# A routed mixture of experts in fixed 128-row rounds: room for 212 slots of 32 rows instead of 179

## The chip, the cores and the metric

The kernel runs on one core of one Trainium2 chip. The metric is device time in microseconds, the median of several executions. All arithmetic is in 32-bit floats.

## The reference, cut to what matters

One encoder layer is applied to 512 + 256 = 768 tokens of width 1024: layer norm, an input projection to 8192 columns, a gMLP branch, a bidirectional HGRN2 recurrence, an output projection and a second layer norm. Then follows the part that this case is about, a routed mixture of experts:

```python
scores = jax.nn.sigmoid((xt @ w_router).astype(f32))     # 768 x 64
...                                                      # grouped choice of TOP_K = 6 of N_EXPERTS = 64
w = w / w.sum(-1, keepdims=True) * ROUTED_SCALE
...
hb = jax.nn.silu(xb @ w_e_gate[e]) * (xb @ w_e_up[e])    # 1024 -> 256, for the rows of expert e
return (hb @ w_e_down[e]).astype(f32) * g[:, None]       # 256 -> 1024
...
x = layer_norm(ALPHA * x + moe(x))                       # with one shared expert added
```

768 tokens with 6 experts each give 4608 rows of routed work, 72 an expert on average. How many rows each expert gets is known only when the kernel runs.

## The kernel before

Until about 1175 us the kernel does all that comes ahead of the routed experts. While it does so, VectorE and TensorE work out a plan. The experts are ranked by their number of rows, largest first. `rooms()` says, when the program is built, how many units of 32 rows (`UNIT`) the expert of each rank is given, and `ranks_in_turn()` says in which order the ranks are worked through (`TURN`): four small ones, then large, small and middle ones mixed, and rank 0, the largest, last. `STARTS[j]` is the first unit of the j-th expert in turn. The units stand one behind the other, four to a round of 128 rows, so that there are `NR` rounds; `first_round(j)` and `last_round(j)` are those in which expert j's units lie. Rows of an expert that do not fit its room go into rest blocks of 128 rows behind the rounds, worked by a loop whose count `nrest` is found at run time; rank 0 has a small room, and its other rows go there.

`NREST` is the largest number of rest blocks that can be; the tables have `NCOL = NR + NREST + 1` columns. A table (`tbldi`, `tblti`) holds for every slot the token's row, or a number out of bounds where the slot is empty; both indirect transfers of a round carry a bounds check with `oob_is_err=False`.

A round t is made of these steps, and TensorE's program is unrolled over the rounds:

- GpSimd gathers 128 token rows of `x2_dram` into `xg` (L1794, four rounds ahead, with a wait for TensorE), and scatters the 128 finished rows of the round before to `y_dram` (L1800).
- `gathered_turn(t)` (L1007): eight transposes on TensorE, evicted by ScalarE to `xT` (L1259).
- `up(t)` (L1020): for each of eight chunks and each piece of `pieces(t)` one matmul with the tokens as weights and the expert's 512 gate and up columns moving. A piece (j, o, w) is expert j's rows o to o + w of the round; w is the number of array columns in use. It waits for `s_wgu`, the expert's gate and up weights.
- ScalarE's silu (L1266), VectorE's product (L1735), `hidden_turn(t)` (L1031), ScalarE's eviction (L1273).
- `down(t - 1)` (L1046) is put between `up(t)` and `hidden_turn(t)`: four matmuls for each piece, into `pB`, evicted with the row's gate by ScalarE (L1280).

TensorE's order is thus `up(t)`, `down(t-1)`, `hidden_turn(t)`, `gathered_turn(t+2)`, `up(t+1)`.

The experts' weights (gate, up and down, three transfers of 1024 KB) live in six buffers: expert j uses number j % 6 (`rA`, `ew`, `rEF`, `rCD` twice, `rB`). SyncE's queue loads them: the gate and up weights of expert j + 6 as soon as `up` of expert j's last round is done, the down weights as soon as its `down` is done (L565, L569). All waits of that queue stand in the order of the rounds.

Behind the last round come the rest blocks (L1066, L1073, L1080), then each tile's six routed rows are read back, added on TensorE (L1102), GpSimd and VectorE, normalised and stored.

Of the kernel before, what the change touches and what calls it, by code (L numbers as in the profile page):

```python
# [48 lines left out]
UNIT = 32  # L49
UNITS = P // UNIT  # L50


def rooms():

    return [1] + [4] * 10 + [3] * 32 + [2] * 21


def ranks_in_turn():
# [5 lines left out]


ROOMS = rooms()
TURN = ranks_in_turn()
STARTS = [sum(ROOMS[r] for r in TURN[:j]) for j in range(E + 1)]
# [81 lines left out]

def pieces(t):

    spans = []
    for j in range(E):
        a = max(STARTS[j], t * UNITS) - t * UNITS
        z = min(STARTS[j + 1], (t + 1) * UNITS) - t * UNITS
        if a < z:
            spans.append((j, a, z))
    whole = [z for _, _, z in spans] == [UNITS]
    step = UNITS if whole else 2 if all(a % 2 == z % 2 == 0 for _, a, z in spans) else 1  # L160
    return [(j, o * UNIT, step * UNIT) for j, a, z in spans for o in range(a, z, step)]


class Chain:
# [17 lines left out]
def build(nc, d):  # L182
    with ExitStack() as ctx:
# [454 lines left out]
        def _(pe):  # L638
# [371 lines left out]
            def up(t):  # L1010

                n = t % 2
                pe.wait_ge(xt_ready, t + 1)
                if t >= 2:
                    pe.wait_ge(h_ready, t - 1)
                for j, _, _ in pieces(t):
                    pe.wait_ge(s_wgu[j % NB], 32 * (j // NB + 1))
                for c in range(KC):
                    for j, o, w in pieces(t):
                        last = mm(gu[n][o:o + w, :], xT[n][:, c, o:o + w],  # L1020
                                  at(gate_up_home(j % NB)[0], gate_up_home(j % NB)[1] + c * F, [[2 * D, 2], [1, F]]),
                                  start=(c == 0), stop=(c == KC - 1))
                last.then_inc(gu_filled, 1)
# [12 lines left out]
            def down(t):  # L1036
                n = t % 2
                pe.wait_ge(ht_ready, t + 1)
                if t >= 1:
                    pe.wait_ge(y_ready, t)  # L1040
                for j, _, _ in pieces(t):
                    pe.wait_ge(s_wd[j % NB], 16 * (j // NB + 1))
                for m in range(2):
                    for k in range(2):
                        for j, o, w in pieces(t):
                            last = mm(pB[o:o + w, m * 512:(m + 1) * 512], hT[n][:, k, o:o + w],  # L1046
                                      wd[j % NB][:, k, m * 512:(m + 1) * 512], start=(k == 0), stop=(k == 1))
                last.then_inc(y_filled, 1)
# [811 lines left out]
```

## Time and profile before

| | |
|---|---|
| median of three executions | 1848.39 us (1846.36 to 1848.59) |
| profiled execution, its own time | 1846.36 us |
| profiled execution, its span | 1844.1 us |
| TensorE busy, whole span | 1739.5 us, 94% |
| mean granted TensorE clock | 0.981 of full speed |
| rounds of routed experts | about 1193.6 to 1758.2 us |

The span runs from the first to the last instruction of the profiled execution; 2.26 us of its time lie outside it. "Busy" of an engine is the time in which it had an instruction at work; ends of matmuls are modelled, so that a wait behind a matmul can be shorter in the rows than it was. Start times of instructions are the firmer ground. The granted clock is given as a share of full speed.

### The profile page before, as it was taken

What the parts mean: (1) busy time and instruction counts of PE and PEld (TensorE: products, weight loads), DVE (VectorE), ACT (ScalarE), POOL (GpSimd) and SP (SyncE); (2) the same over time, 40 slices, a digit from 0 to 9 for tenths busy, and PEclk for the clock granted to TensorE, in tenths of its full rate; (3) what the DMA queues carried; (4) which work ended last, traced back from release to release, by engine and by line L of the source; (5) the groups of instructions that cost most, each with busy time, mean ns of one, the idle gap of its engine ahead of it and who ended that gap; (6) DMA issues with size and microseconds to landing.
All of it is one profiled execution on the core that took longest, in us unless ns stands there. A gap on an engine that the chain in (4) does not pass through costs nothing.

```text
span 1844.1 us, 20293 instructions
## 1 busy us (share of the span) xinstructions
PE 1739.5 (94%) x7961; PEld 894.8 (49%) x7961; DVE 651.7 (35%) x1000; ACT 300.9 (16%) x439; POOL 131.8 (7%) x143
## 2 busy tenths in 40 slices
PE   6999999999999999999999998799999899899966
PEld 3444456666666655556555554433333333333322
DVE  5011028988888874100112668300000000000018
ACT  1111111111111111112000230022222122121210
POOL 0000000000000000000000002311111111111112
PEclk9999999999999999999999999899999899999988
DMA  6114110111011001111117002899999999999757
GB/s 222 45 46 160 46 34 24 34 34 32 24 34 34 12 1 45 49 53 34 52 51 280 35 23 93 346 369 417 416 417 414 412 412 411 407 411 401 316 215 312
DMA packets 122662, 330.80 MB, mean 179 GB/s; under 512 B 9536, under 2 KB 65888, under 8 KB 104416
## 3 DMA queue, kind: packets, MB, share of 16 engines
q1 hardware_dynamic: 109200, 292.06, 40.9%
q0 software_dynamic: 13392, 37.77, 5.2%
q8 instruction: 49, 0.80, 0.2%
q14 instruction: 21, 0.17, 0.0%
HBM read 307.24 MB, written 33.55 MB: 185 GB/s over the span
## 4 chain that ended last, share of the span: by engine, by line
PE 73%; DVE 10%; SPq 8%; DMA 7%; issue 2%; ACT 1%; DVEq 0%; POOLq 0%; POOL 0%; ACTq 0%
PE pA L1020 11%; PE pg L667 11%; PE pg L694 10%; PE pg L817 9%; SPq L565 5%; PE pB L1046 5%; PE pB L848 4%; DMA rCD<-w_e_up 4%; PE pB L895 2%; PE pA L895 2%; PE pA L840 2%; PE pg L707 2%; PE pB L750 2%; SPq L569 2%; PE pX L908 2%
## 5 line engine op out<-in xcount | busy, mean ns | idle before, releaser
L694 PE MATMUL pg<-rA,hw 128*128 128x384 f32 x768 | 259.6, 486 | 0.7 <-ACT aTr L1154 0.7
L1735 DVE TENSOR_TENSOR rows<-rows,pA 128x256 f32<-128x256 f32 x45 | 18.9, 421 | 552.2 <-ACT rows L1266 552.2
L667 PE MATMUL pg<-rEF,rA 128*128 128x512 f32 x448 | 195.5, 598 | 3.1 <-ACT rCD L1133 3.1
L694 PEld LDWEIGHTS pg<-rA,hw 128*128 128x128 f32 x768 | 140.6, 190 | 84.1 <-ACT aTr L1154 0.9
L817 PE MATMUL pg<-rA,hw 128*128 128x384 f32 x512 | 165.3, 486 | 0.0
L1020 PE MATMUL pA<-rCD,aTr 128*32 128x512 f32 (+1 forms) x704 | 158.8, 604 | 0.3 <-DMA rB<-w_e_up 0.3
L667 PEld LDWEIGHTS pg<-rEF,rA 128*128 128x128 f32 x448 | 85.8, 192 | 110.1 <-issue 110.1
L817 PEld LDWEIGHTS pg<-rA,hw 128*128 128x128 f32 x512 | 97.2, 190 | 67.6
L1020 PE MATMUL pA<-rA,aTr 128*32 128x512 f32 (+2 forms) x384 | 126.8, 618 | 1.1 <-ACT aTr L1259 1.1
L1020 PE MATMUL pA<-rB,aTr 128*32 128x512 f32 (+1 forms) x368 | 112.1, 612 | 13.8 <-DMA rA<-w_e_up 11.7
L1020 PE MATMUL pA<-rEF,aTr 128*32 128x512 f32 (+1 forms) x368 | 109.3, 604 | 5.5 <-DMA rCD<-w_e_up 5.5
L1020 PE MATMUL pA<-ew,aTr 128*32 128x512 f32 (+2 forms) x352 | 108.3, 601 | 1.6 <-DMA rCD<-w_e_up 1.6
L848 PE MATMUL pB<-rB,hw 128*128 128x384 f32 x256 | 83.9, 486 | 0.0
L1046 PE MATMUL pB<-rCD,rows 128*32 128x512 f32 (+1 forms) x352 | 79.8, 595 | 0.0
L1778 POOL MEMSET hw<- 128x1024 f32 x2 | 1.8, 952 | 984.9 <-PE pB L848 984.9
L1020 PEld LDWEIGHTS pA<-rCD,aTr 128*32 128x32 f32 (+1 forms) x704 | 43.3, 118 | 55.0 <-issue 53.5
L1147 ACT ACTIVATE rEF<-pg 128x384 f32<-128x384 f32 x48 | 23.5, 490 | 283.5 <-PE pg L694 283.5
L1266 ACT ACTIVATE rows<-pA 128x256 f32<-128x256 f32 x45 | 17.2, 383 | 300.7 <-PE pA L1020 300.7
L848 PEld LDWEIGHTS pB<-rB,hw 128*128 128x128 f32 x256 | 48.6, 190 | 33.9
L1046 PE MATMUL pB<-rA,rows 128*32 128x512 f32 (+2 forms) x192 | 61.6, 595 | 0.0
L1007 PE MATMUL pg<-con,hw 128*128 128x128 f32 x368 | 50.3, 281 | 11.9 <-DMA hw<-x_dram,rows 10.7
L1525 DVE TENSOR_TENSOR ew<-pA,rEF 128x768 f32<-128x768 f32 x8 | 7.7, 958 | 141.3 <-PE pA L840 141.3
(304 smaller groups left out, 2362.8 us busy)
## 6 DMA issues: line engine op xcount, KB each, us to landing
rCD<-w_e_gate SPq DMA_DIRECT2D x22, 1024.0 KB
rCD<-w_e_up SPq DMA_DIRECT2D x22, 1024.0 KB
rCD<-w_e_down SPq DMA_DIRECT2D x22, 1024.0 KB
hw<-w_in SPq DMA_DIRECT2D x40, 512.0 KB, 4.1
rA<-w_e_gate SPq DMA_DIRECT2D x11, 1024.0 KB
rA<-w_e_up SPq DMA_DIRECT2D x11, 1024.0 KB
rA<-w_e_down SPq DMA_DIRECT2D x11, 1024.0 KB
ew<-w_e_gate SPq DMA_DIRECT2D x11, 1024.0 KB
```

The source lines that it names most:

```text
L565: sp.dma_start(slabs(gate_up[n][:, m * 2 * D:(m + 1) * 2 * D], KC), src[bass.ds(e, 1), :, :, :].rearrange("e p c n -> (e p) c n")).then_in ...
L569: sp.dma_start(wd[n], wd_d[bass.ds(e, 1), :, :, :].rearrange("e p j n -> (e p) j n")).then_inc(s_wd[n], 16)
L667: last = mm(big_bank(fill), x1T[:, c, i * P:(i + 1) * P], strip[n % 2][:, c, :], start=(c == 0), stop=(c == KC - 1))
L694: last = mm(pg[:, n * 512:n * 512 + HALF], hw3[m][:, c, :], x1T[:, c, n * HALF:(n + 1) * HALF], start=(c == 0), stop=(c == KC - 1))
L707: last = mm(pg[:, (i % 2) * 512:(i % 2) * 512 + 512], x1T[:, c, i * P:(i + 1) * P], g_strip[c // 4][:, c % 4, :], start=(c == 0), stop=(c ...
L750: last = mm(buf[:, o:o + P], kt[:, i * P:(i + 1) * P], qt[:, i * P:(i + 1) * P], start=True, stop=True)
L817: last = mm(pg[:, n * 512:n * 512 + HALF], hw3[m][:, c, :], x1T[:, c, n * HALF:(n + 1) * HALF], start=(c == 0), stop=(c == KC - 1))
L848: last = mm(pB[:, n * 512:n * 512 + HALF], hw3[1][:, c, :], rT[:, c, n * HALF:(n + 1) * HALF], start=(c == 0), stop=(c == KC - 1))
L895: last = mm(pair[i % 2][:, n * 512:(n + 1) * 512], mT[:, c, i * P:(i + 1) * P], wo_sb[:, c, n * 512:(n + 1) * 512], start=(c == 0), stop=( ...
L1007: last = tr(pg[:, c * P:(c + 1) * P], xg[t % 2][:, c:D:KC], ident)
L1020: last = mm(gu[n][o:o + w, :], xT[n][:, c, o:o + w], at(gate_up_home(j % NB)[0], gate_up_home(j % NB)[1] + c * F, [[2 * D, 2], [1, F]]), s ...
L1046: last = mm(pB[o:o + w, m * 512:(m + 1) * 512], hT[n][:, k, o:o + w], wd[j % NB][:, k, m * 512:(m + 1) * 512], start=(k == 0), stop=(k == 1))
```

## The change

The rooms by rank were 1 unit for rank 0, 4 for ranks 1 to 10, 3 for ranks 11 to 42 and 2 for the other 21. They become 2 units for rank 0, 4 for ranks 1 to 42 and 2 for the other 21. The order of the ranks stays. The sum of the units goes from 1 + 40 + 96 + 42 = 179 to 2 + 168 + 42 = 212, so `NR` from 45 to 53; `NREST` goes from 54 to 46, `NCOL` stays at 100.

`pieces(t)` is rewritten: before, one step (128, 64 or 32 rows) was chosen for the whole round, the largest that suits all experts in it; now each expert's share is cut by itself, into 4 units if it fills the round, else 2 where it starts on an even unit, else 1.

```diff
 def rooms():
 
-    return [1] + [4] * 10 + [3] * 32 + [2] * 21
+    return [2] + [4] * 42 + [2] * 21
...
 def pieces(t):
 
-    spans = []
+    out = []
     for j in range(E):
         a = max(STARTS[j], t * UNITS) - t * UNITS
         z = min(STARTS[j + 1], (t + 1) * UNITS) - t * UNITS
-        if a < z:
-            spans.append((j, a, z))
-    whole = [z for _, _, z in spans] == [UNITS]
-    step = UNITS if whole else 2 if all(a % 2 == z % 2 == 0 for _, a, z in spans) else 1
-    return [(j, o * UNIT, step * UNIT) for j, a, z in spans for o in range(a, z, step)]
+        while a < z:
+            n = 4 if a == 0 and z == 4 else 2 if a % 2 == 0 and z - a >= 2 else 1
+            out.append((j, a * UNIT, n * UNIT))
+            a += n
+    return out
```

Worked out from these lines, before and after:

| | before | after |
|---|---|---|
| rounds of one piece of 128 rows | 3 | 21 |
| rounds of two pieces of 64 | 17 | 32 |
| rounds of pieces of 32 (four, in the last round three) | 25 | 0 |
| rounds | 45 | 53 |
| pieces | 136 | 85 |
| experts begun in a round, mean | 64/45 = 1.42 | 64/53 = 1.21 |

## Rows read from the trace of the kernel before

**Rows 1.** The page: busy time of the engines, and GB/s in 40 slices.
```profile
span 1844.1 us, 20293 instructions
PE 1739.5 (94%) x7961; PEld 894.8 (49%) x7961; DVE 651.7 (35%) x1000; ACT 300.9 (16%) x439; POOL 131.8 (7%) x143
...
GB/s 222 45 46 160 46 34 24 34 34 32 24 34 34 12 1 45 49 53 34 52 51 280 35 23 93 346 369 417 416 417 414 412 412 411 407 411 401 316 215 312
```

**Rows 2.** Stretches: us, busy by engine, then clock, DMA share, GB/s.
```profile
1203.60:1320.80 117.20, 117.20 (x929) 43.22 (x932) 4.21 (x10) 26.78 (x40) 19.22 (x19) 1.00 1.01 413
1320.80:1435.20 114.40, 106.12 (x738) 39.55 (x738) 3.79 (x9) 25.23 (x38) 20.24 (x20) 0.98 1.02 416
...
1193.60:1758.20 564.60, 540.15 (x3708) 199.56 (x3707) 18.95 (x45) 119.98 (x179) 88.00 (x87) 0.98 0.98 397
```

**Rows 3.** ScalarE in order of time: the silu of single rounds (start, us).
```profile
1210.67 0.38 ACT L1266 ACTIVATE rows<-pA 128x256 f32<-128x256 f32 x1 [6.00 <-PE pA L1020]
1222.38 0.38 ACT L1266 ACTIVATE rows<-pA 128x256 f32<-128x256 f32 x1 [5.98 <-PE pA L1020]
1234.23 0.38 ACT L1266 ACTIVATE rows<-pA 128x256 f32<-128x256 f32 x1 [5.98 <-PE pA L1020]
1245.76 0.38 ACT L1266 ACTIVATE rows<-pA 128x256 f32<-128x256 f32 x1 [5.79 <-PE pA L1020]
1257.63 0.38 ACT L1266 ACTIVATE rows<-pA 128x256 f32<-128x256 f32 x1 [5.97 <-PE pA L1020]
...
1304.45 0.38 ACT L1266 ACTIVATE rows<-pA 128x256 f32<-128x256 f32 x1 [5.96 <-PE pA L1020]
1316.14 0.38 ACT L1266 ACTIVATE rows<-pA 128x256 f32<-128x256 f32 x1 [5.96 <-PE pA L1020]
...
1351.23 0.38 ACT L1266 ACTIVATE rows<-pA 128x256 f32<-128x256 f32 x1 [5.96 <-PE pA L1020]
1362.99 0.38 ACT L1266 ACTIVATE rows<-pA 128x256 f32<-128x256 f32 x1 [5.84 <-PE pA L1020]
...
1398.53 0.38 ACT L1266 ACTIVATE rows<-pA 128x256 f32<-128x256 f32 x1 [5.98 <-PE pA L1020]
...
1422.89 0.38 ACT L1266 ACTIVATE rows<-pA 128x256 f32<-128x256 f32 x1 [5.97 <-PE pA L1020]
1445.08 0.38 ACT L1266 ACTIVATE rows<-pA 128x256 f32<-128x256 f32 x1 [16.32 <-PE pA L1020]
...
1749.69 0.38 ACT L1266 ACTIVATE rows<-pA 128x256 f32<-128x256 f32 x1 [5.96 <-PE pA L1020]
```

**Rows 4.** TensorE's waits, 1193 to 1759 us: total, times, longest.
```profile
PE pA L1020 <- DMA rA<-w_e_up: 11.7, 2, 7.6
PE pA L1020 <- DMA rCD<-w_e_up: 7.2, 4, 2.4
```

**Rows 5.** DMA: a queue (packets, MB, share) and issues of a line.
```profile
q0 software_dynamic: 13392, 37.77, 5.2%
...
rA<-w_e_gate SPq DMA_DIRECT2D x11, 1024.0 KB
```

**Rows 6.** The chain that ended last (start, us): `up` of rounds 1, 2, 4, a `down`.
```profile
1203.61 7.02 PE pA L1020 x32
1210.62 3.43 PE pB L1046 x16
1215.31 7.00 PE pA L1020 x64
...
1238.85 6.87 PE pA L1020 x16
```

**Rows 7.** TensorE in order of time: the last slot table products.
```profile
1173.53 4.22 PE L961 MATMUL pg<-rCD 128*128 128x200 f32 x24
```

**Rows 8.** The chain that ended last: the rest block.
```profile
1758.21 7.08 PE pA L1066 x16
...
1767.39 5.38 PE pB L1080 x8
```

## The prediction

> **What bounds the kernel now.** I began with the page: TensorE is busy for 94% of the span, and the DMA rate is low until about two thirds of it and then stays at 401 to 417 GB/s for ten slices [rows 1]. So there are two kernels in one: a first part that TensorE sets alone, and the rounds of the routed experts, in which both TensorE and the transfers are near full. The change touches only the second.
>
> The busy times by stretch show how near the two are to each other there [rows 2]. In the first 117 us of full rounds TensorE is busy all the time at clock 1.00, with the DMA engines full as well at 413 GB/s. In the next stretch TensorE falls to 106.12 of 114.40 us while the DMA engines stay full at 416 GB/s. That looks as if the store of six preloaded experts were used up, after which the weights are late now and then. The waits say what TensorE then waits for: the up weights of the next expert, in single waits of up to 7.6 us [rows 4].
>
> How many rounds wait, and how long, I read from start times, since ends of matmuls are modelled. Each round has one silu, whose start follows `up(t)` [rows 3]. There are 45 of them (45 rounds); the first shown here is that of round 1, at 1210.67, the last that of round 44, at 1749.69: 539.02 us for 43 steps. 34 of the steps are between 11.53 and 11.87 us, together 400.66 us, mean 11.78; they are TensorE's own pace. The other 9 are 12.16 to 22.19 us (the largest is 1422.89 to 1445.08), together 138.36 us. Above 9 x 11.78 = 106.0 us that is 32.3 us of waiting for weights, in all of the stage. No step before round 18 is among them: up to 1398.53 (round 17) the rounds run at TensorE's pace.
>
> So the rounds cost 45 x 11.78 us of TensorE and some 32 us of late weights. TensorE's order has no slack in it: a step of 11.70 us is `up` 7.00, `down` 3.43 [rows 6] and two sets of transposes, the 1.27 left, one behind the other.
>
> **Is a round cheaper if its pieces are larger?** This is the point on which the sign hangs. `up` of round 1 (two pieces of 64, 32 records) takes 7.02 us in the chain, that of round 2 (four of 32, 64 records) 7.00, that of round 4 (one of 128, 16 records) 6.87 [rows 6]. Narrow pieces run beside each other in the array, so that a round costs the same however it is cut; 0.13 us of a whole round's 6.87 is the most there is to gain. The steps say the same: 1304.45 to 1316.14, among rounds of 32s alone, 11.69 us; the two steps around whole round 4 (1234.23, 1245.76, 1257.63) are 11.53 and 11.87, mean 11.70 [rows 3]. A switch between neighbours of 32 and of 64 shows as 11.85 (1222.38 to 1234.23), one from 128 to 64 as 11.76 (1351.23 to 1362.99). So one step is 11.70 with like neighbours, plus 0.15 where `up` and the `down` ahead of it are cut into 32s and 64s, plus 0.06 for 128 and 64.
>
> The Trainium skill, "TensorEngine Tiling (Array Packing)", Key Properties, says that a change of the tiling mode drains TensorE. The trace agrees with some 0.15 us, 11.85 against 11.70. If each border between 128 and 64 cost that as well, in both directions, the changed kernel would have 18 such borders of 0.15, 2.7 us in place of the 0.5 that I take below.
>
> **The change part by part.**
>
> 1. Rounds added. 45 become 53. All are unrolled and run in full, filled or not, since a round's products take as long for empty rows. The changed kernel has no piece of 32, and 9 runs of whole rounds (round 2, 7 and 8, 13 and 14, and so on to 48 to 50). From silu 1 to silu 52 there are 51 steps: 51 x 11.70 = 596.7, plus 9 x 0.06 = 0.5, together 597.2 us. Bounds: by the mean of the steps without a wait, 51 x 11.78 = 600.8; by the shortest single step, 11.53, 588.0. I take 597.2 because the rows of rounds of like form are what the changed kernel is made of.
>
> 2. Waits for weights removed. The bytes stay. The 64 experts and one rest block are 65 x 3 x 1024 KB = 204.5 MB; the indirect queue moved 37.77 MB [rows 5], and 4608 rows x 4096 bytes, once in and once out, are 37.75 MB: only real rows move, empty slots cost none, so eight more rounds add none. That is 3.146 + 37.75/64 = 3.74 MB an expert, at the 412 GB/s or so of the full stretches 9.07 us. TensorE asked for an expert every 45/64 x 11.78 = 8.28 us, faster than that, and used up the store. It will ask every 53/64 x 11.71 = 9.70 us, slower than it can be supplied. The store lasts through the start too: no room shrinks, so each expert is asked for in the same round as before or a later one, and before, rounds up to 17 did not wait. The dense parts behind that, four rounds of 64s that begin five experts, give 4 x 11.7 / 5 = 9.36 us an expert, still above 9.07. The time between the release of a buffer and its next use is 3 or 4 whole rounds nearly everywhere (2 at the first expert), 35 us and more for 3.74 MB, where it was 3 or 2. I take no wait. Its upper bound is what there is now, 32.3 us; the lower is 0.
>
> 3. Fewer pieces, 136 to 85: 51 x 12 products less. They lay beside others in the array and cost nothing: `up` takes 7.00 us with 64 records and 7.02 with 32 [rows 6]. Without that cover they would cost at most what a whole round gains, 0.13 us, in 18 rounds more, 2.3 us of gain; the lower bound of item 1 holds it.
>
> 4. The indirect transfers: eight more gathers and scatters. GpSimd is busy 88.0 of 564.6 us [rows 2], about 2 us a round of 11.7; it is hidden by TensorE's round. ScalarE with 119.98 us and VectorE with 18.95 us have the same cover.
>
> 5. The plan ahead of the rounds. `NCOL` stays 100, the table products stay at 200 columns [rows 7], and VectorE's work has the same shapes, so that the rounds begin when they do now. Cost 0.
>
> 6. The rest blocks. One ran: L1066 shows 16 records, eight products in two passes, and L1080 8 [rows 8]. So now nothing overflows outside rank 0, and rank 0 has at most 32 + 128 rows. With larger rooms nothing else can overflow, and rank 0 has at least the mean of 72 rows, over its 64: again exactly one block. Behind the last silu everything stays: 1749.69 to 1844.1, 94.4 us. The rest block's weights are asked for behind expert 58's last round, 48 of 53, where it was 41 of 45: a round more of time. Cost 0.
>
> **Sum.** 597.2 - 539.0 = +58.2 us, made of eight steps more (93.6 at 11.70), less 32.3 of waits, less 3 of cheaper steps (43 x (11.78 - 11.71)). The profiled execution would have 1846.36 + 58.2 = 1904.6 us, with a span of 1902.3. It is 2.0 us under the median of the runs shown; against that median the time is 1848.39 + 58.2 = 1906.6. I say 1906.
>
> **The rivals.**
>
> A, "the transfers set the stage anyway". The bytes do not change and the DMA engines are full, so the time would stay at 1848. For it speaks the DMA share of 1.01 to 1.02 [rows 2]. Against it: for 51 steps to fit into 539.0 us a step must be 10.57 us, and no step is under 11.53. TensorE alone is over it. Chance 0.02.
>
> B, "larger pieces make the round faster": the other side. It leaves no round in 32s, 25 before, and takes their drains away. It decides from a step of 10.57 us on; at 10.4, say, 51 steps are 530.4 us, 8.6 less than now, 1840 us. For it: half of the steps now carry 0.15 for switches. Against it: 6.87 against 7.00 us for `up` of a whole round, and the mean of 11.70 around whole rounds. Chance 0.02.
>
> C, "the waits stay": if weights are late again, by bursts or because transfers run into gathers, the 32.3 us come on top in part or in whole: up to 1939 us, at half of it 1923. For it: the DMA engines are full at 413 GB/s in the first stretch, with the store at its largest. Against it the 9.70 us asked for against 9.07 supplied. Chance 0.08.
>
> D, forecast: TensorE's pace for 53 rounds, no waits. 1906 us. Chance 0.88, and its own range is the two bounds of item 1, 588.0 and 600.8, so 1897 to 1910; with scatter 1899 to 1912.
>
> **How the numbers follow.** About 0.2% is what a measurement of this kernel can tell from no change. Slower by over 0.2%: D and C, 0.96. Within 0.2%: A, 0.02. Faster: B, 0.02. The range begins at 1899 and reaches towards half of C's waits at 1917, since that is where an error of the supply would put it.
>
> **What would show it.** The 53 silus should stand 11.70 to 11.8 us apart with no step over 12.2; silu 1 at about 1210.7 and the last near 1808. TensorE's waits on w_e_up should be gone, and SyncE's issues out of the chain that ended last. The DMA rate in the stage should fall from 397 to about 397 x 564.6 / 622.8 = 360 GB/s, and the indirect queue should move 37.8 MB as before. The granted clock should be 1.00 in the rounds. A step above 12 with a wait on w_e_up would speak for C; a step under 11.5 for B. I would be wrong as well if more than one rest block ran, some 15 us each (from 1758.21 to 1767.39 + 5.38 [rows 8]) and 3 MB of weights, or if the start of the rounds moved.

## The result, and the profile after

The changed kernel takes 1904.09 us (median of four, 1901.08 to 1906.15), the kernel before 1847.38 us in the executions beside it (four, 1842.89 to 1848.59). The ratio is 1.031, with a 95% interval of 1.0288 to 1.0333: 56.7 us slower. The forecast was 1906 us, 58.2 us slower, in a range of 1899 to 1917. The profiled execution took 1900.44 us, with a span of 1898.6.

The page of the kernel after, first: busy times, granted clock, GB/s, the indirect queue, and who holds the chain that ended last.

```profile
span 1898.6 us, 18081 instructions
...
PE 1816.5 (96%) x6817; PEld 954.7 (50%) x6817; DVE 655.2 (35%) x1008; ACT 322.4 (17%) x471; POOL 148.0 (8%) x159
...
PEclk9999999999999999999999999999999999999988
...
GB/s 215 45 44 191 8 33 34 34 33 22 33 33 33 1 21 46 55 33 56 50 223 87 34 1 325 367 413 390 385 381 363 398 353 376 389 379 360 212 195 316
...
q0 software_dynamic: 15696, 37.77, 5.0%
...
PE 87%; DVE 9%; DMA 1%; issue 1%; ACT 1%; DVEq 0%; SPq 0%; POOLq 0%; POOL 0%; ACTq 0%
```

Against [rows 1], TensorE has 1144 records fewer and 77 us more of busy time. The DMA rate in the stage no longer stands at 401 to 417 GB/s but between 353 and 413. SyncE's queue and the weights have left the chain; nearly all of it is TensorE. In the kernel before the chain was held by:

```profile
PE 73%; DVE 10%; SPq 8%; DMA 7%; issue 2%; ACT 1%; DVEq 0%; POOLq 0%; POOL 0%; ACTq 0%
```

The indirect queue moved 37.77 MB, as in [rows 5].

The stretches answer to [rows 2] (us, busy by engine, clock, DMA share, GB/s):

```profile
1203.60:1320.80 117.20, 117.20 (x512) 48.13 (x510) 4.21 (x10) 27.09 (x41) 19.24 (x20) 1.00 1.00 405
1320.80:1435.20 114.40, 114.40 (x458) 48.61 (x455) 4.20 (x10) 24.90 (x38) 20.23 (x20) 1.00 0.98 383
1193.60:1811.00 617.40, 615.34 (x2556) 258.91 (x2554) 22.30 (x53) 141.00 (x211) 104.20 (x103) 1.00 0.93 362
```

TensorE is now busy in all of the second stretch as well, where it was 106.12 of 114.40 us, and the rate over the stage is 362 GB/s. These are all waits that its rows hold from 1193 to 1812 us, no weights among them; they answer to [rows 4]:

```profile
PE pB L1046 <- ACT rows L1273: 1.1, 1, 1.1
PE pX L1031 <- DVE rows L1735: 0.9, 1, 0.9
```

The silus of rounds 1, 19, 20 and 52, for [rows 3]:

```profile
1210.22 0.38 ACT L1266 ACTIVATE rows<-pA 128x256 f32<-128x256 f32 x1 [6.00 <-PE pA L1020]
...
1420.41 0.38 ACT L1266 ACTIVATE rows<-pA 128x256 f32<-128x256 f32 x1 [5.82 <-PE pA L1020]
1431.82 0.38 ACT L1266 ACTIVATE rows<-pA 128x256 f32<-128x256 f32 x1 [5.68 <-PE pA L1020]
...
1804.30 0.38 ACT L1266 ACTIVATE rows<-pA 128x256 f32<-128x256 f32 x1 [5.83 <-PE pA L1020]
```

From the first to the last of them there are 51 steps in 594.08 us, 11.65 each, none above 11.87 us; before, 43 steps took 539.02. That is 55.1 us more, and the spans differ by 54.5. Round 1 starts within 0.5 us of where it did, and what follows the last silu takes 94.3 us, before 94.4. So the whole change lies between two silus, as the prediction had it.

One thing is new in these steps: from round 19 to round 20 it is 11.41 us, where rounds 18, 19 and 20 are all whole, shorter than any step before. I sorted the steps of both traces by how often the width of the pieces (128, 64 or 32; transposes are 128) changes along TensorE's order in one step, `up(t-1)`, `down(t-2)`, transposes, `up(t)`:

| changes in a step | before, steps without a wait | after |
|---|---|---|
| 0 | | 11.41 (4 steps) |
| 1 | 11.53 (2) | 11.56 (16) |
| 2 | 11.71 (11) | 11.73 (29) |
| 3 | 11.85 (20) | 11.87 (1) |

One line fits both: 11.40 us plus 0.155 for each change, within 0.07 us everywhere (the table has the steps from round 3 on). It was fitted after the result; the runs below that change rooms or cut were forecast with it.

The chain shows the same where a whole round stands alone between 64s and where whole rounds follow each other (start, us), rounds 2 and 50 with their neighbours:

```profile
1214.87 6.87 PE pA L1020 x16
1221.74 3.58 PE pB L1046 x16
1225.32 0.37 PE pX L1031 x2
1225.69 0.89 PE pg L1007 x8
1226.58 7.02 PE pA L1020 x32
1233.60 3.63 PE pB L1046 x8
...
1774.07 6.87 PE pA L1020 x16
1780.93 3.43 PE pB L1046 x8
1784.37 0.22 PE pX L1031 x2
1784.59 0.89 PE pg L1007 x8
1785.48 7.02 PE pA L1020 x32
```

A change of width adds some 0.15 to 0.2 us to whichever piece stands behind it. `down` takes 3.58 us (in 64s) or 3.63 (whole) behind an `up` of another width, and 3.43 behind its own in both cases. The two transposes of `hidden_turn` (L1031) take 0.37 us behind a `down` in 64s and 0.22 behind a whole one. So a whole `up` of 6.87 us against 7.02 is not a cheaper piece: it stands behind transposes of its own width.

### The profile page after: what moved, and what is told of

It is laid out like the page before. It is cut to its first block, busy times and chain, and to the rows that moved or that the text cites. A ratio compares the mean times of both kernels' runs of the same rounds, so it can differ in the third digit from the quotient of the medians.

```text
span 1898.6 us, 18081 instructions
## 1 busy us (share of the span) xinstructions
PE 1816.5 (96%) x6817; PEld 954.7 (50%) x6817; DVE 655.2 (35%) x1008; ACT 322.4 (17%) x471; POOL 148.0 (8%) x159
## 3 DMA queue, kind: packets, MB, share of 16 engines
q0 software_dynamic: 15696, 37.77, 5.0%
## 4 chain that ended last, share of the span: by engine, by line
PE 87%; DVE 9%; DMA 1%; issue 1%; ACT 1%; DVEq 0%; SPq 0%; POOLq 0%; POOL 0%; ACTq 0%
PE pA L1020 19%; PE pg L667 10%; PE pB L1046 10%; PE pg L694 9%; PE pg L817 9%; PE pB L848 4%; PE pg L1007 3%; PE pB L895 2%; PE pA L895 2%; PE pA L840 2%; PE pg L707 2%; PE pB L750 2%; PE pX L908 1%; PE pA L787 1%; PE pA L750 1%
## 5 line engine op out<-in xcount | busy, mean ns | idle before, releaser
L1020 PE MATMUL pA<-rCD,aTr 128*64 128x512 f32 (+1 forms) x416 | 155.4, 594 | 0.0
L1020 PE MATMUL pA<-ew,aTr 128*64 128x512 f32 (+1 forms) x256 | 113.9, 598 | 0.0
L1020 PE MATMUL pA<-rEF,aTr 128*64 128x512 f32 (+1 forms) x256 | 113.2, 595 | 0.0
L1020 PE MATMUL pA<-rA,aTr 128*64 128x512 f32 (+1 forms) x240 | 106.8, 598 | 0.0
L1020 PE MATMUL pA<-rB,aTr 128*64 128x512 f32 (+1 forms) x192 | 84.7, 594 | 0.0
L1020 PEld LDWEIGHTS pA<-rCD,aTr 128*64 128x64 f32 (+1 forms) x416 | 53.6, 153 | 55.6 <-issue 54.8
L1046 PE MATMUL pB<-rCD,rows 128*64 128x512 f32 (+1 forms) x208 | 79.8, 596 | 0.0
L1007 PE MATMUL pg<-con,hw 128*128 128x128 f32 x432 | 58.7, 280 | 11.6 <-DMA hw<-x_dram,rows 10.4
L1259 ACT ACTIVATE aTr<-pg 128x1024 f32<-128x1024 f32 x54 | 55.4, 1025 | 27.5 <-PE pg L1007 27.5
L1007 PEld LDWEIGHTS pg<-con,hw 128*128 128x128 f32 x432 | 53.5, 192 | 12.3 <-DMA hw<-x_dram,rows 12.3
```

The source lines that it names most:

```text
L1007: last = tr(pg[:, c * P:(c + 1) * P], xg[t % 2][:, c:D:KC], ident)
L1020: last = mm(gu[n][o:o + w, :], xT[n][:, c, o:o + w], at(gate_up_home(j % NB)[0], gate_up_home(j % NB)[1] + c * F, [[2 * D, 2], [1, F]]), s ...
L1259: fn(xT[t % 2], slabs(pg[:, :], KC), ACT.Copy).then_inc(xt_ready, 1)
```

## The experiments

All ratios are to the kernel before, in executions beside the kernel's own, with 95% intervals; that kernel's median in the three groups was 1846.44, 1846.71 and 1846.16 us. Only the cut of the pieces, the rooms, the order or the amount loaded is changed, never a wait.

**Less to load, old rooms.** From the seventh expert on, half of the down weights, one sixth of the expert's bytes, is not loaded. The products stay and run on old numbers, so this kernel does not compute the layer.

```diff
-            def load_down(e, n):
-                sp.dma_start(wd[n], wd_d[bass.ds(e, 1), :, :, :]...
+            def load_down(e, n, full=False):
+                c = D if full else D // 2
+                sp.dma_start(wd[n][:, :, 0:c], wd_d[bass.ds(e, 1), :, :, 0:c]...
...
-                load_down(e, j)
+                load_down(e, j, True)
```

> The kernel before, 45 rounds, but from the seventh expert on (and for the rest block) only the first 512 of the 1024 columns of the down weights are loaded; the products stay, on the old numbers in the other half. An expert then costs 2.62 + 0.59 = 3.21 MB, 7.8 us at 412 GB/s, under the 8.3 us in which TensorE asks for one. Theory of the prediction: no step of the rounds above 12 us, silu 1 to silu 44 in 43 x 11.78 = 507 us where it was 539, time 1847.4 - 32 = 1815 us. Rival (the waits are not a matter of bytes, but of the order of the queue or of the pieces in 32s): the nine long steps stay, time 1840 to 1848 us.

Measured: 1814.49 us, ratio 0.9818 (0.9801 to 0.9834). First and last silu (the code stands one line lower):

```profile
1214.83 0.38 ACT L1267 ACTIVATE rows<-pA 128x256 f32<-128x256 f32 x1 [6.00 <-PE pA L1021]
...
1721.44 0.38 ACT L1267 ACTIVATE rows<-pA 128x256 f32<-128x256 f32 x1 [5.97 <-PE pA L1021]
```

506.61 us for 43 steps, and no step above 12. So the 32.3 us read from start times go with the bytes, and they are all there was to win: 539.02 - 506.61 = 32.4 us, by the medians 1846.4 - 1814.5 = 31.9.

They are not all waiting, however. First the kernel before: the stretch from silu 1 to silu 44, one inside its longest step (us, busy by engine, clock, DMA share, GB/s), and two of TensorE's products in the latter (start, us). Then silu 1 to silu 44 in this run:

```profile
1210.67:1749.69 539.02, 516.66 (x3580) 191.65 (x3580) 18.11 (x43) 115.40 (x173) 85.05 (x84) 0.98 1.00 405
1435.25:1440.39 5.14, 5.14 (x12) 1.61 (x14) 0.00 (x0) 0.00 (x0) 0.00 (x0) 0.50 1.00 394
...
1436.12 1.06 PE L1020 MATMUL pA<-rB,aTr 128*64 128x512 f32 x1
...
1436.98 1.06 PE L1020 MATMUL pA<-rB,aTr 128*64 128x512 f32 x1
```

```profile
1214.83:1721.44 506.61, 506.61 (x3580) 185.57 (x3580) 18.11 (x43) 115.40 (x172) 85.06 (x84) 1.00 0.95 370
```

The kernel before leaves TensorE idle for 539.02 - 516.66 = 22.4 us. The same 3580 records then keep it busy for 516.66 us, and for 506.61 where no weight is late: 10 us more. The granted clock accounts for them. The longest wait, 7.6 us, ends at 1435.25; the clock fell during it, and for the 5 us behind it was 0.50, the lower of its two levels, 1.2 and not 2.4 GHz. The products of a piece start 0.86 us apart there, where a pass takes 0.44 us at clock 1.00 (7.00 us for 16 [rows 6]). By estimate, a mean clock of 0.98 over 539 us is some 22 us at 0.50, which costs an engine that is busy half of it, 11 us; in this run the mean is 1.00. So a late weight costs its wait and, behind the longer waits, a stretch at the lower clock.

**Less to load, new rooms.** The same edit in the changed kernel.

> The changed kernel, 53 rounds, with the same half of the down weights left out. Theory: TensorE sets the rounds alone, so nothing moves: 51 steps in 594 us, time 1902 to 1906 us. Rival (the transfers still hold the changed kernel, by contention in the array's reads or by small waits that no row names): faster by more than 4 us.

Measured: 1902.36 us, ratio 1.0302 (1.0285 to 1.0319), as expected; the changed kernel had 1904.09. The first and the last silu:

```profile
1212.02 0.38 ACT L1267 ACTIVATE rows<-pA 128x256 f32<-128x256 f32 x1 [6.00 <-PE pA L1021]
...
1806.08 0.38 ACT L1267 ACTIVATE rows<-pA 128x256 f32<-128x256 f32 x1 [5.83 <-PE pA L1021]
```

594.06 us, where the changed kernel has 594.08: the transfers play no part in it any more. The same sixth of bytes is worth 32 us in one kernel and nothing in the other.

**47 rounds, and 49.** The kernel before with other rooms, its own cut.

```diff
-    return [1] + [4] * 10 + [3] * 32 + [2] * 21
+    return [2] + [4] * 18 + [3] * 24 + [2] * 21
```

```diff
-    return [1] + [4] * 10 + [3] * 32 + [2] * 21
+    return [2] + [4] * 26 + [3] * 16 + [2] * 21
```

> The kernel before with rooms of 2, 4 x 18, 3 x 24, 2 x 21 units: 188 units, 47 rounds, old way of cutting. From the two traces a step is 11.40 us plus 0.155 for each change of the pieces' width along TensorE's order; for the 45 steps from silu 1 to 46 that is 530 us, and before it was 539 with the waits. Theory (the stage is the larger of the two, with waits shrinking as TensorE gets slower): waits of 10 to 16 us left, 539 to 546 us, time 1847 to 1854 us. Rival (each added round costs the same, 56.7/8 = 7.1 us): 1847.4 + 14.2 = 1861.6 us.

> The same with 2, 4 x 26, 3 x 16, 2 x 21 units: 196 units, 49 rounds. TensorE's 47 steps from silu 1 to 48 are 551 us by the same count. Theory: waits nearly gone (0 to 3 us), 551 to 554 us, time 1859 to 1863 us; from here on each further round costs its full 11.7 us or so. Rival (7.1 us a round): 1847.4 + 28.4 = 1875.8 us.

Measured with 47 rounds: 1850.15 us, ratio 1.0017 (1.0007 to 1.0027), in the expected range. Three steps above 12 us are left, 48.72 us together, 13.4 above the pace of the others. One of them, then the last silu:

```profile
1625.05 0.38 ACT L1266 ACTIVATE rows<-pA 128x256 f32<-128x256 f32 x1 [5.95 <-PE pA L1020]
1642.15 0.38 ACT L1266 ACTIVATE rows<-pA 128x256 f32<-128x256 f32 x1 [11.37 <-PE pA L1020]
...
1755.43 0.38 ACT L1266 ACTIVATE rows<-pA 128x256 f32<-128x256 f32 x1 [5.97 <-PE pA L1020]
```

Measured with 49 rounds: 1856.86 us, ratio 1.0052 (1.0035 to 1.0068), some 2 us under the 1859 to 1863 expected. There is no step above 12, and silu 1 to silu 48 take 550.77 us, where the count by changes of width gave 551:

```profile
1212.71 0.38 ACT L1266 ACTIVATE rows<-pA 128x256 f32<-128x256 f32 x1 [6.00 <-PE pA L1020]
...
1763.48 0.38 ACT L1266 ACTIVATE rows<-pA 128x256 f32<-128x256 f32 x1 [5.98 <-PE pA L1020]
```

The miss is thus not in the rounds: in the profiled execution what follows the last silu takes 1854.2 - 1763.48 = 90.7 us, where it is 94.4 in the kernel before. 1.7 us of that is the `down` of the rest block (L1080), 3.69 us here and 5.38 there [rows 8], with the granted clock at 1.00 here and 0.68 there; the rest I leave open.

So the cost of rounds is not a straight line. From silu to silu, which leaves that end out, rounds 46 and 47 cost 542.83 - 539.02 = 3.8 us together, 48 and 49 7.9, and the last four, to 53, 594.08 - 550.77 = 43.3 us, 10.8 each; they stay under 11.7 since the whole rounds save changes of width. (The medians give 3.7, 6.7 and 47.2.) The first ones run in the time in which TensorE waited anyway.

**The new cut alone, old rooms.** With the new rooms, the old and the new `pieces` give the same list in all 53 rounds, so the cut does nothing in the changed kernel, and undoing it there would give the same program. With the old rooms it does. The edit is the second half of the change's diff.

> The change's other half alone: the old rooms (45 rounds), the new way of cutting each share by itself. 21 rounds now hold pieces of 64 beside pieces of 32, where they were four of 32. Theory A (the step of 11.40 us plus 0.155 for each change of width holds inside a round too, and pieces of unlike width cannot run beside each other): each mixed round goes from one pass of 64 and 32s to two, up to 10.5 us more, and some 24 changes of width of 0.155, 3.7 us; 21 rounds x 14 = up to 300 us, less the 32 us of waits that it hides: 1950 to 2110 us. Theory B (unlike pieces run beside each other as like ones do, fewer instructions are free): 1847 us, within 4.

Measured: 2085.91 us, ratio 1.1299 (1.1270 to 1.1327), 239 us slower, in the range of theory A. Here is TensorE in round 2 (start, us, operation, count), two of its eight chunks. Expert 4 has a piece of 64 and one of 32, expert 5 one of 32:

```profile
1217.29 1.62 PE L1020 MATMUL pA<-rCD,aTr 128*64 128x512 f32 x3
1218.30 0.62 PE L1020 MATMUL pA<-rB,aTr 128*32 128x512 f32 x1
1218.75 0.59 PE L1020 MATMUL pA<-rCD,aTr 128*32 128x512 f32 x1
1218.75 0.59 PE L1020 MATMUL pA<-rB,aTr 128*32 128x512 f32 x1
1219.28 1.62 PE L1020 MATMUL pA<-rCD,aTr 128*64 128x512 f32 x3
1220.28 0.62 PE L1020 MATMUL pA<-rB,aTr 128*32 128x512 f32 x1
```

The two pieces of 32, of different experts, start together at 1218.75; the piece of 64 starts only at 1219.28, when they are all but done, although its columns are not theirs. A chunk takes 1219.28 - 1217.29 = 1.99 us, where 16 passes of like pieces take 7.00 us for eight chunks [rows 6], 0.87 each. By estimate that is four passes in place of two, 4 x 0.44 (7.00 / 16), and two changes of width of some 0.12. Eight chunks in `up` and four in `down` make 12 x 1.12 = 13.4 us for each such round. A step that holds both a mixed `up` and a mixed `down` should take 11.7 + 13.4 = 25.1 us, and the one from silu 4 to silu 5 does; steps that hold only one of them are shorter, 15 to 21 us.

```profile
1267.09 0.38 ACT L1266 ACTIVATE rows<-pA 128x256 f32<-128x256 f32 x1 [5.81 <-PE pA L1020]
1292.17 0.38 ACT L1266 ACTIVATE rows<-pA 128x256 f32<-128x256 f32 x1 [14.84 <-PE pA L1020]
```

The Trainium skill, "TensorEngine Tiling (Array Packing)", Key Properties, says that tiles work independently and that a change of mode drains the engine. The run agrees with both: pieces of one width overlap, pieces of two widths do not, and each change costs a drain.

**Pieces of 32 throughout, new rooms.**

```diff
-            n = 4 if a == 0 and z == 4 else 2 if a % 2 == 0 and z - a >= 2 else 1
+            n = 1
```

> The changed kernel with every piece cut to 32 rows, 212 pieces instead of 85. By 11.40 us plus 0.155 for each change of width: two changes in each step (transposes at 128, then 32s, then transposes), 51 x 11.71 = 597.2 us from silu 1 to 52, 3 us more than the 594.1 of the changed kernel, time 1905 to 1908 us. Rival (the number of matmuls costs): 2.5 times as many, above 1915 us.

Measured: 1904.57 us, ratio 1.0313 (1.0284 to 1.0342), just under the 1905 to 1908 expected, and 596.70 us from silu 1 to silu 52, by the count 597.2:

```profile
1211.43 0.38 ACT L1266 ACTIVATE rows<-pA 128x256 f32<-128x256 f32 x1 [6.01 <-PE pA L1020]
...
1808.13 0.38 ACT L1266 ACTIVATE rows<-pA 128x256 f32<-128x256 f32 x1 [5.96 <-PE pA L1020]
```

212 pieces cost 596.70 - 594.08 = 2.6 us more than 85, by the silus; the medians cannot tell them apart. The added changes of width would by the count make 3.7 us, so nothing is left for the number of matmuls; the rival falls.

**64 and 32 in turn, new rooms.**

```diff
-            n = 4 if a == 0 and z == 4 else 2 if a % 2 == 0 and z - a >= 2 else 1
+            n = 2 if t % 2 == 0 else 1
```

> The changed kernel with the even rounds cut into pieces of 64 and the odd ones into pieces of 32, so that up of a round and down of the round before never have the same width. Theory (each change of width costs 0.155 us): three changes in each step, 51 x 11.865 = 605.1 us, 11 us more than the changed kernel, 1913 to 1917 us, steps of 11.85 to 11.87 throughout. Rival (11.85 had to do with the weights arriving in those rounds, not with the width): steps of 11.70, time as with pieces of 32 alone, 1905 to 1908 us.

Measured: 1912.86 us, ratio 1.0362 (1.0333 to 1.0391), a little under the 1913 to 1917 expected. 604.17 us from silu 1 to silu 52, steps of 11.84 to 11.86, as the first of them show:

```profile
1223.46 0.38 ACT L1266 ACTIVATE rows<-pA 128x256 f32<-128x256 f32 x1 [5.97 <-PE pA L1020]
1235.31 0.38 ACT L1266 ACTIVATE rows<-pA 128x256 f32<-128x256 f32 x1 [5.96 <-PE pA L1020]
```

One more change of width in each of 51 steps costs 604.17 - 596.70 = 7.5 us against the run of 32s alone, 0.146 each. It is the width, not the weights.

**Another order, old rooms.** Six of the small experts are moved to the end, then ten (`small[4:14]` in place of `small[4:10]`); then eight stand first and thirteen last. Rooms, rounds and bytes are those of the kernel before.

```diff
-    first, small = small[:4], small[4:]
+    first, last, small = small[:4], small[4:10], small[10:]
...
-    return first + [r for _, r in mixed] + [0]
+    return first + [r for _, r in mixed] + last + [0]
```

> The kernel before (45 rounds, old cut) with six of the small experts moved from the mixed part to the end of the turn. The transfers set the pace of rounds 18 to 43, and behind the last weights TensorE still has several rounds to do; with small experts at the end fewer rounds are left then. Theory: the waits shrink by 3 to 8 us, time 1839 to 1844 us. Rival (the small ones at the end ask for two experts a round and wait there instead, or the rest block's weights end last): 1847 us, within 3.

Measured: 1834.55 us, ratio 0.9936 (0.9910 to 0.9961): 12 us faster than the kernel before, by the interval 7 to 17, and under the 1839 to 1844 us expected. SyncE's issue of the rest block's up weights, the last but one transfer of weights, in the kernel before and then in this run (start, us):

```profile
1729.21 1.09 SPq L565 DMA_DIRECT2D rCD<-w_e_up  x1
...
1730.72 7.07 PE pA L1020 x64
```

```profile
1729.05 1.15 SPq L565 DMA_DIRECT2D rCD<-w_e_up  x1
...
1732.04 8.76 PE pA L1020 x48
...
1749.51 7.08 PE pA L1066 x16
```

The second line of each is TensorE's chain. The weights are asked for at the same time, and the transfers end at the same time too: in both the DMA rate falls from over 370 GB/s in the 4 us before 1740 to under 170 in the 4 us behind it. But at 1732 us TensorE begins `up` of its last round, 44, where in the kernel before it had just begun that of round 43. So the rest block begins at 1749.51 and not at 1758.21 [rows 8], 8.7 us earlier, a little more than was expected. Seen over the whole stage, silu 1 to silu 44:

```profile
1212.10:1740.86 528.76, 512.12 (x3544) 190.63 (x3542) 18.11 (x43) 115.40 (x173) 85.05 (x84) 0.99 1.01 411
```

That is 10.3 us less than 539.02; TensorE is idle for 16.6 us where it was 22.4, and busy for 4.5 us less, at a mean clock of 0.99 for 0.98. The waits alone shrank by 5.7 us, as expected; the lower clock behind them was not in the expectation.

From the rest block's start to the end of the span it is 82.0 us against 85.9. These 3.9 us are not shown to come from the order: the run of 49 rounds, in the order of the kernel before, has 82.0 us there too.

> As the run with six small experts at the end (12 us faster than before), with ten. The last six loads are all small experts there already, so the pace at the end is the same; theory (what counts is only how many rounds of TensorE are left behind the last weights, and that is fixed by the last six): 1831 to 1838 us, as with six. Rival (each small expert moved takes demand out of the middle, so more is better): 1826 to 1830 us.

> As before it, with eight small experts first and thirteen last, none in the middle. Theory: the transfers are full from the start in either case and their bytes are the same, so the end stays where it is with six last, 1831 to 1838 us; the waits are only moved. Rival: eight small ones at the start ask for two experts a round while the store is filled, and wait there, and thirteen at the end wait in each round, 1840 us and more.

Measured with ten: 1834.69 us, ratio 0.9941 (0.9924 to 0.9957), the same as with six. With eight and thirteen: 1832.78 us, ratio 0.9929 (0.9913 to 0.9946), in the range of the theory again; whether its 2 us are real the intervals do not say. Both have four long steps, all at the end, rounds 40 to 44. Of the kernels that compute the layer the last order has the lowest median, but its interval overlaps those of the other two.

## Why the prediction was right, and which term was off

What bounds the stage: right, with one name wrong. With fewer bytes the stage is 32.4 us shorter, for 32.3 read from the start times; the waits in [rows 4] add up to 18.9. I called the 32.3 us "waiting for weights" and put the gap to the named waits down to modelled ends. But TensorE is idle for only 22.4 us; the other 10 are its own work at a lower granted clock behind the longer waits, which the 0.98 of the second stretch in [rows 2] hinted at. The sum does not suffer, since both parts go when the weights are in time: in the rounds of the changed kernel the clock is 1.00 and TensorE waits for no weights.

Item 1, the rounds: the term that was mis-sized. "51 x 11.70 plus 9 x 0.06, together 597.2 us" measured 594.08, 3.1 us less, and that is most of why the span rose by 54.5 and not by 58.2 us. (The medians differ by 56.7 us; that they lie nearer to the forecast is scatter between executions.) I held that a whole round could gain 0.13 us at most, and that like neighbours always give 11.70. But 11.70 holds two changes of width to the transposes and back; whole rounds have the same width as the transposes, so that the step to the third of three in a row has none and takes 11.41. The weighing of the drains was off on the same point: some 0.15 for a change was the right price, but I counted only what borders between 128 and 64 would add, not what whole rounds take away. The step of 11.76, which I read as a border at 0.06, has two changes like the steps of 11.70. The steps of the kernel before, sorted by changes (11.53, 11.71, 11.85), already show the price; the line through both kernels gives 593.5.

Item 2, the waits: right. All of them are gone, and the test with fewer bytes shows that nothing is left to gain from the transfers. Its arithmetic of supply (9.07 us an expert) also gives the point from which a round costs its full price: 9.07 x 64/11.7 is 49.6 rounds. With 49 the waits were gone, with 47 13.4 us were left.

Item 3, fewer pieces: right. Larger pieces cost nothing less in themselves (85 against 212 pieces, 2.6 us, no more than the changes of width account for). That the new cut would be ruinous with the old rooms, 239 us, I had not seen; the new rooms are all even, so that no round mixes widths.

Items 4 to 6: right, as nothing moved ahead of silu 1 (1210.22 against 1210.67) or behind the last (94.3 against 94.4 us), one rest block ran, and the indirect queue moved the same bytes.

Of the rivals, A and B needed a step of 10.57 us; none was under 11.41. B had a true core, the drains, worth some 0.3 us a step and not 1.1. C, waits that stay, did not happen: no step above 11.87. The run of 47 rounds shows such a case, where waits and added rounds stand side by side.

## What to carry to other kernels

Where two resources are both near full, work out for each how long one unit of work takes, here 8.28 us an expert for TensorE and 9.07 for the transfers: work added to the faster one is cheap up to the crossing, here four rounds for 11.8 us, and costs its full price beyond, four more for 43.3. Read what lateness costs from the steps of something that happens once a round, not from the sum of named waits: the step also holds what the engine loses at a lower clock behind the wait. Before more room is bought with padding, try the order: with the bytes fixed, putting the small experts where the last weights arrive won 12 us by the medians, some 9 of them in the rounds, without changing a size.

## What the runs showed of the hardware

- A change of the width of a matmul's pieces (32, 64, 128 columns) costs some 0.15 us each time (0.146 in the run cut in turn, 0.155 by the line through both kernels), transposes at 128 columns included.
- Pieces of like width on different columns run beside each other (four of 32 in 7.00 us, as two of 64 in 7.02), pieces of 64 and 32 do not: 1.99 us a chunk for 0.87.
- Late weights cost more than their waits: in the kernel before, 22.4 us of idle TensorE and 10 us at the lower granted clock behind the waits (a pass in 0.86 us at 0.50, in 0.44 at 1.00). Without late weights the clock was 1.00 throughout the rounds.
- An empty slot of an indirect transfer costs no bytes but a packet. The indirect queue went from 13392 to 15696 packets at 37.77 MB, 2304 more for 16 more transfers, 144 each, as many as in the others (13392 / 144 = 93).
